# A two-block transformer kernel: compressed attention weights laid out with 32 places per head, rope angles on GpSimd, ada pieces moved, softmax bookkeeping merged

## The chip, the cores and the metric

The kernel runs on one core of one Trainium2 chip. A core has five engines with queues of their own: TensorE (PE: matrix products and flips, which are transposes through the identity), VectorE (DVE), ScalarE (ACT), GpSimd (POOL) and SyncE (SP), which issues nearly all DMAs here. They synchronize by semaphores. The metric is the device time of one execution in microseconds (us); lower is better.

## The reference

All arithmetic is float32; the sequence is 256 tokens (two tiles of 128), the model width 1024. Two layers of a first block are followed by two layers of a second one.

```
first block, per layer:  mod = silu(c) @ w_ada + b_ada              # six vectors of 1024: "modulation"
  proj = modulate(rmsnorm(x)) @ w_in                                # 5856 columns
  q = rmsnorm(q_lat) @ w_uq; kv = rmsnorm(c_kv) @ w_ukv; rope on q and k
  MLA attention (8 heads), stick-breaking attention (8), MoBA attention (8, one block: causal)
  x += gate1 * ((sum of sigmoid-gated projections) @ w_out); x += gate2 * (relu(h @ w_ff1)^2 @ w_ff2)
second block, per layer: proj = rms_norm(x) @ w_in_2
  forgetting attention (4 heads), dilated attention (4 heads, each score weighted by how often it counts),
  NSA attention (8 heads in 2 groups) = gate0 * compressed + gate1 * selected + gate2 * window, where
    k_cmp, v_cmp = gelu(windows @ w1) @ w2                          # 15 compressed positions
    o_c = softmax(q @ k_cmp^T, masked) @ v_cmp                      # weights: 8 heads x 15 per token
  x += rms_norm(mix @ w_out); x += rms_norm((silu(conv(a)) * conv(b)) @ w_down)
```

## The kernel before

**Weights.** They are streamed from HBM in pieces of up to 512 KB through a ring of ten slots (`RAW`), in one order written out by hand (`stream`). SP loads piece u when piece u - 10 has been used by its reader. The large products are made three times in a reduced format: ACT rounds a piece into `high` (`highs`, L1323), DVE subtracts to get the rest, `ring_r` (`split_quarter`, L1747), and PE adds three products (L701). `high` has four slots of its own. The first projection runs in units of four pieces (units 0 to 8 have 464 columns, or fewer). `IN_STEPS` says how many pieces of `w_ada` are put beside each unit. DVE reads those itself: an `ada_step` multiplies the eight rows' share of a piece into an accumulator with two instructions (L1850, L1852), and after four steps PE sums the accumulator over partitions (`modulation(u)`), placed behind a unit by `IN_OUT`.

**Rope angles.** Behind unit 2 (`LATE_AT`) of layer 0, the late parameters are flipped into columns. DVE computes the angles (`late_parameters` from L1991 on: product with the frequencies, reduction by multiples of 2 pi), each instruction waiting for the one before it (`link`). ACT takes the sine (L1453), and DVE waits for it before it goes on with `beside(3)`.

**q stage.** After the projection PE makes q in two units of three pieces (`w_uq`) and k, v in two of one piece (`w_ukv`); between them the stream has a unit of gate columns (marked `later`), whose splits DVE makes ahead of the copies out of the banks. After the last copy DVE ropes q and tells PE, which flips q and k (`turns`).

**Softmax loops.** `softmax_heads` runs on five engines, two heads a job: PE makes scores (step i), DVE adds the mask and takes the row maxima (L1936), scales them (L1942), ACT exponentiates (L1409) with the sums in `rs`, DVE takes reciprocals and multiplies by gates (L1955, L1959, one job later), POOL multiplies (L651), PE flips the weights (L710), ACT copies them to `pT`, PE multiplies by v, DVE copies out. The second block has twelve jobs per layer; between their steps stand those of `compressed(i)`: flips and products that make the compressed k and v (i = 0, 1), their scores (2), the softmax (2 to 4), and at i = 5 the flips of its weights `pc`. PE flips each head's 128 x 15 weights for each token tile alone: sixteen flips into four banks (two heads each), and as two banks are ACT's, PE waits for ACT's copies into `pcT`. `vcm` (the compressed v) and `pcT` have 15 rows in use and zeros below.

Of the kernel before, what the change touches and what calls it, by code (L numbers as in the profile page):

```python
# [12 lines left out]
ALU = mybir.AluOpType  # L13
# [37 lines left out]
CMP_L, CMP_ST, CMP_H = 32, 16, 256  # L51
# [62 lines left out]
def two_blocks(nc, x_in, c_in, positions, w_ada, b_ada, norm1_g, norm2_g, w_in, q_norm_g, w_uq,  # L114
# [5 lines left out]
    with ctx:  # L120
# [38 lines left out]
        stat = sb("stat", [P, 24])  # L159
# [58 lines left out]
        hT = gf[:, HOFF:HOFF + 4 * GRP * NCMP].rearrange("p (a n) -> p a n", a=4)  # L218
        KOFF = HOFF + 4 * GRP * NCMP
        kcT = gf[:, KOFF:KOFF + NCMP]  # L220

        vcm = gf[:, KOFF + 16:KOFF + 16 + GRP * HD].rearrange("p (g d) -> p g d", g=GRP)
# [5 lines left out]
        pc = kf[:, 0:T * NSA * NCMP].rearrange("p (t h n) -> p t h n", t=T, h=NSA)  # L228
        pc2 = kf[:, 240:240 + T * NSA * NCMP].rearrange("p (t h n) -> p t h n", t=T, h=NSA)
        pcs = kf[:, 480:480 + T * NSA].rearrange("p (t h) -> p t h", t=T)  # L230
        pcT = kf[:, 496:496 + NSA * S].rearrange("p (h s) -> p h s", s=S)
# [31 lines left out]
        pos_cast = sem("pos_cast")  # L263
        angles = sem("angles")
# [139 lines left out]
        IN_STEPS = [[2, 2, 2, 4, 4] + [2] * 5, [0, 4, 4, 4] + [2] * 6]  # L404
        IN_OUT = [{2: 4, 3: 5, 5: 6, 6: 7, 8: 8, 10: 9}, {2: 4, 3: 5, 4: 6, 6: 7, 8: 8, 10: 9}]
# [4 lines left out]
        for l in range(LAYERS1):  # L410
# [199 lines left out]
        LATE_AT = 2  # L610
# [4 lines left out]
        def _(pool):  # L615
# [43 lines left out]

            pool.memset(qz[:, :, :], 0.0).then_inc(zeroed, 1)  # L660
            IN_TURN = ((0, 0), (0, 1), (1, 0), (1, 1))
            IN_TURN_TWICE = ((0, 0), (0, 1)) * 2 + ((1, 0), (1, 1)) * 2
            for l in range(LAYERS1):
                rstd_parts(IN_TURN)
                rstd(12, QR)
# [19 lines left out]
        def _(pe):  # L685
# [327 lines left out]
            def softmax_heads(jobs, beside=None, after_scores=None):  # L1013

                pt, out_bank = {}, None
                for i in range(len(jobs) + 3):
# [16 lines left out]
                    if i >= 3:  # L1033
# [103 lines left out]
            for l in range(LAYERS1):  # L1137
# [21 lines left out]
                for _ in range(2):  # L1159
                    linear((for_dve, for_dve), lambda c, t: lat(6 + c)[:, t * P:(t + 1) * P])  # L1160
                quarters = gate_quarters()
# [32 lines left out]
            for l in range(LAYERS2):  # L1194
# [41 lines left out]
                def compressed(i):  # L1236
# [6 lines left out]
                    elif i == 1:  # L1243
# [45 lines left out]
        def _(act):  # L1289
# [110 lines left out]
            def softmax_heads(jobs, beside=None):  # L1400
                for i in range(len(jobs) + 2):
                    if beside is not None:
                        beside(i)
                    if i < len(jobs):
                        for e in range(2):
                            n = (2 * i + e) % NSM
                            seen.more(s_masked)
                            for t, cols in enumerate((slice(0, P), slice(P, 3 * P))):
                                ins = act.activation(sm[:, n, cols], sm[:, n, cols], ACT.Exp, scale=jobs[i]["scale"],  # L1409
# [39 lines left out]
            def late_parameters():  # L1449
                columns_out((2, 3, 4, 5), (104, 104, 120, 120))  # L1450

# [37 lines left out]
            for l in range(LAYERS1):  # L1489
# [20 lines left out]
                for u in range(1 if l else 0, 9):  # L1510
# [9 lines left out]
                    if l == 0 and u == LATE_AT:  # L1520
                        late_parameters()
# [73 lines left out]
            for l in range(LAYERS2):  # L1595
# [28 lines left out]
                def compressed(i):  # L1624
                    if i == 0:
                        b = tile()
                        copy_out(hT[:, :, :], b[:, 0:P].rearrange("p (a n) -> p a n", n=32)[:, :, 0:GRP * NCMP])
                    elif i == 1:
                        b = tile()
                        act.wait_ge(zeroed, 2 + l + 1)  # L1630
# [886 lines left out]
```

## Time and profile before

| | |
|---|---|
| median of 3 runs | 1762.75 us (1761.47 to 1767.28) |
| profiled execution | 1765.69 us; its span 1764.0 us |
| PE, load of PE weights | 96%, 78% of the span |
| DVE, ACT, POOL | 67%, 47%, 7% |
| mean granted clock of PE | 0.988 |
| HBM read, mean rate | 321.0 MB, 183 GB/s |

Busy shares come from one profiled execution. A PE instruction's end is modelled, so the start of the next one says more than the end of the last. The granted clock is a share of 2.4 GHz: 1.00 is full and 0.50 is 1.2 GHz. "<-" names what ended the idle time before an instruction.

### The profile page before, as it was taken

The numbers are of one execution on the slowest core, as the hardware profiler recorded it, in microseconds if no ns is written. First come the engines' busy times: TensorE is split into PE (matmuls) and PEld (weight loads), VectorE is DVE, ScalarE is ACT, GpSimd is POOL, SyncE is SP. The second block draws the span as 40 slices with busy tenths as digits, with TensorE's granted clock in tenths as the row PEclk, the third lists the DMA queues.
The fourth block names the chain that finished last, engine by engine and source line by source line (L and its number), as shares of the span: only waits on it lengthen the run. The fifth ranks groups of instructions, "written<-read, shape, count | busy, mean of one in ns | idle before, by whom it ended". The sixth has DMA issues, their size and how long they took to land. (4 is left out here: it accounts for less than half of the span.)

```text
span 1764.0 us, 24759 instructions
## 1 busy us (share of the span) xinstructions
PE 1697.8 (96%) x9275; PEld 1381.1 (78%) x9275; DVE 1180.5 (67%) x2156; ACT 836.3 (47%) x1473; POOL 125.9 (7%) x271
## 2 busy tenths in 40 slices
PE   6899999999999999999999999999999999999998
PEld 3787676589887796774799878766998787669986
DVE  6787555866866875657745675655788766657885
ACT  3335364355443352652455353464554544645552
POOL 1000011000000000210000010141000100410000
PEclk8999999999999999999999999899999999999999
DMA  9787424557854975326465646604665466036652
GB/s 340 273 292 240 144 82 142 181 190 265 298 177 153 351 265 173 120 96 215 144 217 189 193 143 225 169 1 141 206 183 187 158 215 179 1 121 215 187 184 84
DMA packets 185913, 323.71 MB, mean 184 GB/s; under 512 B 13541, under 2 KB 101185, under 8 KB 185793
## 3 DMA queue, kind: packets, MB, share of 16 engines
q1 hardware_dynamic: 183200, 320.54, 55.8%
q10 hardware_dynamic: 2592, 1.57, 0.3%
q8 instruction: 74, 1.21, 0.3%
q14 instruction: 47, 0.38, 0.1%
HBM read 321.02 MB, written 1.05 MB: 183 GB/s over the span
## 5 line engine op out<-in xcount | busy, mean ns | idle before, releaser
L1747 DVE TENSOR_TENSOR ring_r<-ring,high 128x1024 fp32r<-128x1024 f32 (+3 forms) x382 | 450.6, 1195 | 274.3 <-ACT high L1323 265.8
L1323 ACT ACTIVATE high<-ring 128x1024 fp32r<-128x1024 f32 (+3 forms) x382 | 393.0, 1037 | 483.1 <-PE bank L701 345.7
L701 PE MATMUL bank<-ring_r,featT_r 128*128 128x512 f32 (+3 forms) x864 | 330.5, 383 | 0.0
L701 PE MATMUL bank<-high,featT_r 128*128 128x512 f32 (+3 forms) x680 | 265.8, 391 | 7.2 <-DVE ring_r L1747 4.6
L701 PE MATMUL bank<-featT_r,high 128*128 128x256 f32 x960 | 272.6, 284 | 0.0
L701 PE MATMUL bank<-featT_r,ring_r 128*128 128x256 f32 x960 | 271.6, 283 | 0.0
L701 PE MATMUL bank<-oT_r,high 128*128 128x256 f32 x960 | 271.6, 283 | 0.0
L701 PE MATMUL bank<-high,oT_r 128*128 128x512 f32 (+3 forms) x680 | 258.2, 380 | 0.0
L701 PE MATMUL bank<-high,gates_r 128*128 128x512 f32 x736 | 230.0, 390 | 3.4 <-DVE ring_r L1747 2.6
L701 PEld LDWEIGHTS bank<-featT_r,high 128*128 128x128 f32 x960 | 184.2, 192 | 1.0 <-DVE ring_r L1747 0.7
L701 PEld LDWEIGHTS bank<-oT_r,high 128*128 128x128 f32 x960 | 184.2, 192 | 0.3 <-issue 0.2
L701 PEld LDWEIGHTS bank<-featT_r,ring_r 128*128 128x128 f32 x960 | 184.2, 192 | 0.0
L701 PEld LDWEIGHTS bank<-ring_r,featT_r 128*128 128x128 f32 x864 | 163.9, 190 | 25.6 <-issue 1.5
L701 PE MATMUL bank<-ring_r,gates_r 128*128 128x512 f32 x432 | 168.3, 389 | 0.0
L701 PEld LDWEIGHTS bank<-high,gates_r 128*128 128x128 f32 x736 | 138.2, 188 | 34.4 <-DVE ring_r L1747 4.3
L701 PEld LDWEIGHTS bank<-high,featT_r 128*128 128x128 f32 x680 | 128.0, 188 | 37.3 <-issue 10.8
L701 PEld LDWEIGHTS bank<-high,oT_r 128*128 128x128 f32 x680 | 127.9, 188 | 19.9
L1852 DVE SCALAR_TENSOR_TENSOR ada<-ring,tiny,ada 128x512 f32<-128x512 f32 x154 | 115.4, 750 | 9.8 <-DMA ring<-in_w_ada 5.1
L651 POOL TENSOR_TENSOR sm<-sm,rs 128x128 f32<-128x128 f32 (+1 forms) x160 | 76.6, 510 | 377.0 <-DVEq L1960 377.0
L1409 ACT ACTIVATE sm<-sm,mx 128x128 f32<-128x128 f32 (+1 forms) x160 | 70.8, 443 | 57.6 <-DVE mx L1942 57.5
L701 PEld LDWEIGHTS bank<-ring_r,gates_r 128*128 128x128 f32 x432 | 81.1, 188 | 16.3
L640 POOL TENSOR_SCALAR stat<-stat 128x1 f32<-128x1 f32 x26 | 12.2, 470 | 827.9 <-ACT sm L1341 827.8
(259 smaller groups left out, 2232.9 us busy)
## 6 DMA issues: line engine op xcount, KB each, us to landing
ring<-in_w_ff SPq DMA_DIRECT2D x128, 512.0 KB, 4.8
ring<-in_w_ada SPq DMA_DIRECT2D x96, 512.0 KB, 5.7
ring<-in_w_up SPq DMA_DIRECT2D x176, 256.0 KB, 3.3
ring<-in_w_in SPq DMA_DIRECT2D x64, 464.0 KB, 5.7
ring<-in_w_in SPq DMA_DIRECT2D x48, 512.0 KB, 5.5
ring<-in_w_in SPq DMA_DIRECT2D x48, 474.0 KB, 4.9
ring<-in_w_down SPq DMA_DIRECT2D x44, 512.0 KB, 3.4
ring<-in_w_out SPq DMA_DIRECT2D x24, 512.0 KB, 5.2
```

Source lines behind the costliest of these rows:

```text
L640: pool.tensor_scalar(stat[:, 4 + t:5 + t], stat[:, 2 * t:2 * t + 1], EPS, None, ALU.add).then_inc(pool_chain, 1)
L651: ins = pool.tensor_tensor(sm[:, n, a:z], sm[:, n, a:z], rs[:, n, t:t + 1].to_broadcast([P, z - a]), ALU.mult)
L701: ins = pe.matmul(o, a, b, start=start, stop=stop, skip_group_check=True)
L1323: act.activation(it["high"], it["raw"], ACT.Copy).then_inc(high_ready, 1)
L1409: ins = act.activation(sm[:, n, cols], sm[:, n, cols], ACT.Exp, scale=jobs[i]["scale"], bias=mx[:, n, t:t + 1], accum_out=rs[:, n, t:t + 1])
L1747: dve.tensor_tensor(it["low"], it["raw"], it["high"].bitcast(F32), ALU.subtract).then_inc(low_ready, 1)
L1852: link(dve.scalar_tensor_tensor(out=acc, in0=row, scalar=by, in1=acc, op0=ALU.mult, op1=ALU.add))
```

## The change

Four edits come together.

1. **Compressed weights.** `pc` gets 32 places per head instead of 15 (the rest zero), so that four heads fill 128 columns. One flip per group and token tile, four in all, goes to one bank and one copy. The compressed v is then needed at rows 0, 32, 64 and 96: the hidden rows of v are written four times over (`hT_v`, two more ACT copies), the v product has a 128-column stationary, and ACT writes four copies of 15 rows into `vcm`, one for each block of a head.
2. **Rope angles** are computed on POOL while DVE goes on. ACT takes the sine behind unit 5 (`SINES_AT`); DVE waits for it only ahead of the rope.
3. **Ada pieces.** Units 4 and 5 have two beside them instead of four. The four left over stand behind the two `w_uq` units, with their DVE steps and `modulation(9)` in the q stage; modulations 5 to 8 move by one place.
4. **Softmax.** The scale and the sign go into the masking instruction (minimum instead of maximum), so the scaling of the maxima goes. Reciprocals and gate products are made for both heads at once, and the heads are told to POOL together.

```diff
-        IN_STEPS = [[2, 2, 2, 4, 4] + [2] * 5, [0, 4, 4, 4] + [2] * 6]
-        IN_OUT = [{2: 4, 3: 5, 5: 6, 6: 7, 8: 8, 10: 9}, ...]
+        IN_STEPS = [[2] * 10, [0, 4, 4, 4] + [2] * 6]
+        IN_OUT = [{2: 4, 4: 5, 6: 6, 8: 7, 10: 8}, ...]
...
                 plain(*[cols_piece(w_uq[l], k0, k0 + 2, (UQ_W * u, UQ_W * u + UQ_W)) for k0 in range(0, QR // P, 2)])
+                for _ in range(0 if l else 2):
+                    ada_piece()
...
+            def angles_of_positions():                      # POOL, behind its first rstd_parts
+                pool.wait_ge(pos_ready, 1)
+                for t in range(T):
+                    pool.tensor_scalar(trig[:, 2, 32 * t:32 * t + 24], cst[:, C_INV:C_INV + 24], posc[:, t:t + 1], None, ALU.mult)
+                    link(pool.tensor_scalar(trig[:, 2, 32 * t + 24:32 * t + 32], ...))
+                turnsn, part_of = tiny[:, 16:80], stat[:, 24:88]
+                for a, ahead in ((1, 0.0), (0, 0.25)):
+                    link(pool.tensor_scalar(turnsn, trig[:, 2, :], 1 / TWO_PI, ahead, ALU.mult, ALU.add))
+                    link(pool.tensor_scalar(turnsn, turnsn, ROUNDER, None, ALU.add))
+                    link(pool.tensor_scalar(turnsn, turnsn, -ROUNDER, None, ALU.add))
+                    src = trig[:, 2, :]
+                    for part in (PI_A, PI_B, PI_C):
+                        link(pool.tensor_scalar(part_of, turnsn, part, None, ALU.mult))
+                        link(pool.tensor_tensor(trig[:, a, :], src, part_of, ALU.subtract))
+                        src = trig[:, a, :]
...
-            pool.memset(pcT, 0.0).then_inc(zeroed, 1)
+            pool.memset(cmp_zero, 0.0).then_inc(zeroed, 1)
...
-                pool.memset(vcm, 0.0).then_inc(zeroed, 1)
+                pool.memset(gf[:, GOFF + 512:GOFF + 512 + 2 * GRP * P], 0.0).then_inc(zeroed, 1)
...
-                                mm(out_bank[HD * e:HD * e + HD, 0:S], vcm[:, e, :], pcT[:, h, :], True, False)
+                                g, block = h // 4, h % 4
+                                mm(out_bank[HD * e:HD * e + HD, 0:S], vcm[:, g, block, :], pcT[:, g, :], True, False)
...
-                                mm(b[0:NCMP, HD * (g + 1):HD * (g + 2)], hT[:, 2 + c, g * NCMP:(g + 1) * NCMP],
+                                mm(b[:, HD * (g + 1):HD * (g + 2)], hT_v[:, c, g, :, :].rearrange("p b n -> p (b n)"),
...
-                        for h2 in range(NSA // 2):
-                            b, at_act[0] = claim(for_act)
-                            for e in range(2):
-                                for t in range(T):
-                                    flip(b[0:NCMP, (2 * e + t) * P:(2 * e + t + 1) * P], pc[:, t, 2 * h2 + e, :],
-                                         for_act.full if e and t else None)
+                        b, at_act[0] = claim(for_act)
+                        for q in range(GRP):
+                            for t in range(T):
+                                flip(b[:, (2 * q + t) * P:(2 * q + t + 1) * P], pc_rows[:, t, q, :],
+                                     for_act.full if q and t else None)
...
-                        for h2 in range(NSA // 2):
-                            b = tile()
-                            copy_out(pcT[0:NCMP, 2 * h2:2 * h2 + 2, :], b[0:NCMP, :].rearrange("p (h s) -> p h s", s=S))
+                        b = tile()
+                        copy_out(pcT, b[:, :].rearrange("p (q s) -> p q s", s=S))
...
-                                                               scale=1.0, scalar=-3e38, op0=ALU.add, op1=ALU.max,
+                                                               scale=-j["scale"], scalar=3e38, op0=ALU.add, op1=ALU.min,
...
-                            dve.tensor_scalar(mx[:, n, :], mx[:, n, :], -j["scale"], None, ALU.mult).then_inc(s_masked, 1)
+                            dve.sem_inc(s_masked, 1)
...
+                        if gate0 is None:
+                            dve.reciprocal(pair, pair).then_inc(weights_ready, 2)
+                        else:
+                            link(dve.reciprocal(pair, pair))
+                            g = gn[:, 1, :].rearrange("p (t n) -> p n t", t=T)[:, gate0:gate1 + 1:gate1 - gate0, :]
+                            dve.tensor_tensor(pair, pair, g, ALU.mult).then_inc(weights_ready, 2)
...
+                for _ in range(0 if l else 2):              # DVE, q stage, ahead of the gate unit's splits
+                    ada_step()
                 split_unit()
...
                     read(for_dve, dve.tensor_copy(qmla[:, 1, u * UQ_W:(u + 1) * UQ_W], b[:, 0:UQ_W]))
+                    for _ in range(2 if u == 0 and l == 0 else 0):
+                        ada_step()
...
+                if l == 0:
+                    modulation_out(l, 9)
                 stored(for_dve)
```

## Rows read from the trace of the kernel before

**Rows 1.** The page, part 1: busy time, share of the span, instructions.
```profile
PE 1697.8 (96%) x9275; PEld 1381.1 (78%) x9275; DVE 1180.5 (67%) x2156; ACT 836.3 (47%) x1473; POOL 125.9 (7%) x271
```

**Rows 2.** Windows of 5 us: busy by engine, PEclk, DMA share, GB/s.
```profile
85.00:90.00 5.00, 1.74 (x3) 0.84 (x3) 4.54 (x7) 0.00 (x0) 0.00 (x0) 0.59 0.00 0
...
1145.00:1150.00 5.00, 5.00 (x21) 3.53 (x20) 3.84 (x19) 2.90 (x13) 2.13 (x4) 0.50 0.00 0
```

**Rows 3.** PE in order of time, units 3 and 4: start, us, what.
```profile
73.00 0.47 PE L701 MATMUL bank<-high,featT_r 128*128 128x464 f32 x1 [1.00 <-ACT big L1312]
...
82.96 0.37 PE L701 MATMUL bank<-high,oT_r 128*128 128x464 f32 x1
88.26 2.04 PE L701 MATMUL bank<-ada,cst 128*128 128x512 f32 x2 [4.92 <-DVEq L1855]
89.31 1.38 PE L701 MATMUL bank<-high,featT_r 128*128 128x464 f32 x1
...
92.97 0.37 PE L701 MATMUL bank<-high,oT_r 128*128 128x464 f32 x1
```

**Rows 4.** DVE in order of time, the same stretch.
```profile
75.25 0.64 DVE L2104 COPY big<-bank 128x464 f32<-128x464 f32 x1
...
76.85 0.24 DVE L1997 TENSOR_SCALAR trig<-cst,posc 128x24 f32<-128x24 f32 x1
...
82.66 1.13 DVE L1747 TENSOR_TENSOR ring_r<-ring,high 128x928 fp32r<-128x928 f32 x1 [1.41 <-ACT high L1323]
83.70 1.53 DVE L1852 SCALAR_TENSOR_TENSOR ada<-ring,tiny,ada 128x512 f32<-128x512 f32 x2
```

**Rows 5.** ACT in order of time, the same stretch.
```profile
81.34 0.31 ACT L1453 ACTIVATE cs<-trig 128x128 f32<-128x128 f32 x1 [6.31 <-DVEq L2011]
```

**Rows 6.** DVE and POOL side by side, in order of time.
```profile
1053.42 1.14 DVE L1747 TENSOR_TENSOR ring_r<-ring,high 128x948 fp32r<-128x948 f32 x1
...
1053.68 0.95 POOL L640 TENSOR_SCALAR stat<-stat 128x1 f32<-128x1 f32 x1 [1.63 <-ACT sm L1341]
...
1054.78 0.19 POOL L643 TENSOR_TENSOR stat<-stat 128x1 f32<-128x1 f32 x1
...
1055.05 0.57 POOL L644 TENSOR_TENSOR stat<-stat,half 128x1 f32<-128x1 f32 x1
```

**Rows 7.** The q stage of layer 0: SP, DVE and PE.
```profile
177.23 1.66 SPq L573 DMA_DIRECT2D ring<-in_w_ukv  x2
...
172.05 4.63 DVE L1747 TENSOR_TENSOR ring_r<-ring,high 128x1024 fp32r<-128x1024 f32 x4 [1.18 <-ACT high L1323]
...
186.91 0.56 DVE L2135 COPY big<-bank 128x384 f32<-128x384 f32 x1 [7.18 <-PE bank L701]
...
196.91 1.95 PE L710 MATMUL bank<-cst,big 128*96 128x128 f32 x16 [0.41 <-DVEq L2147]
```

**Rows 8.** PE in order of time, the compressed flips of both last layers.
```profile
1152.24 1.03 PE L710 MATMUL bank<-cst,kvm 128*15 128x128 f32 x8 [0.47 <-ACT pT L1312]
...
1154.44 1.48 PE L701 MATMUL bank<-wide,qz 128*128 128x128 f32 x8
...
1507.29 1.03 PE L710 MATMUL bank<-cst,kvm 128*15 128x128 f32 x8 [1.70 <-ACT pT L1312]
...
1509.49 1.48 PE L701 MATMUL bank<-wide,qz 128*128 128x128 f32 x8
```

**Rows 9.** ACT, the copy of the compressed v in the third layer.
```profile
1133.10 0.25 ACT L1312 ACTIVATE gates<-bank 15x128 f32<-15x128 f32 x1
```

**Rows 10.** PE's loads waiting for POOL, whole span: us in total, times, longest.
```profile
PEld bank L710 <- POOL sm L651: 13.1, 29, 1.2
```

**Rows 11.** Groups by form, the scaling of the maxima: count, busy us, mean ns.
```profile
L1942 DVE TENSOR_SCALAR mx<-mx 128x2 f32<-128x2 f32 x80 | 15.1, 189 | 11.9
```

**Rows 12.** DVE's weighting in the dilated jobs, without and beside POOL.
```profile
1141.03 0.42 DVE L1950 CUSTOM_DVE_ANT_0 sm<-sm,cst 128x256 f32<-128x256 f32 x1
...
1142.27 0.82 DVE L1950 CUSTOM_DVE_ANT_0 sm<-sm,cst 128x256 f32<-128x256 f32 x1
```

More of the change, by code:

```diff
@@ L263, in two_blocks @@
         pos_cast = sem("pos_cast")
+        pos_ready = sem("pos_ready")
         angles = sem("angles")
@@ L1160, in _ @@
                     linear((for_dve, for_dve), lambda c, t: lat(6 + c)[:, t * P:(t + 1) * P])
+                if l == 0:
+                    modulation(9)
                 quarters = gate_quarters()
@@ L1626, in compressed @@
                         b = tile()
-                        copy_out(hT[:, :, :], b[:, 0:P].rearrange("p (a n) -> p a n", n=32)[:, :, 0:GRP * NCMP])
+                        rows = b[:, 0:P].rearrange("p (a n) -> p a n", n=32)[:, :, 0:GRP * NCMP]
+                        act.wait_ge(zeroed, 2 + l + 1)
+                        act.activation(hT[:, :, :], rows[:, 0:2, :], ACT.Copy)
+                        for c in range(2):
+                            v = rows[:, 2 + c, :].rearrange("p (g n) -> p g n", g=GRP)
+                            ins = act.activation(hT_v[:, c, :, :, 0:NCMP],
+                                                 v.unsqueeze(2).to_broadcast([P, GRP, 4, NCMP]), ACT.Copy)
+                        read(ins)
                     elif i == 1:
                         b = tile()
-                        act.wait_ge(zeroed, 2 + l + 1)
                         act.activation(kcT[:, :], b[:, 0:NCMP], ACT.Copy)
-                        copy_out(vcm[0:NCMP, :, :], b[0:NCMP, HD:3 * HD].rearrange("p (g d) -> p g d", g=GRP))
+                        for block in range(4):
+                            at = slice(CMP_P * block, CMP_P * block + NCMP)
+                            ins = act.activation(vcm[at, :, block, :], b[at, HD:3 * HD].rearrange("p (g d) -> p g d", g=GRP), ACT.Copy)
+                        read(ins)
                     elif i == 3:
@@ L1953, in softmax_heads @@
                                                                    accum_out=rs[:, n, t:t + 1])
[L1954 to L1960 removed]
+                        if j["weight"]:
+                            link(ins)
+                        gate0, gate1 = [hd["gate"] for hd in j["heads"]]
+                        if gate0 is None:
[4 more added lines that the diff above has]
+                            dve.tensor_tensor(pair, pair, g, ALU.mult).then_inc(weights_ready, 2)
                     if fill is not None and i - 1 in fill:
@@ L1995, in late_parameters @@
                 dve.sem_inc(for_dve.read, 1)
-                for t in range(T):
-                    dve.tensor_scalar(trig[:, 2, 32 * t:32 * t + 24], cst[:, C_INV:C_INV + 24], posc[:, t:t + 1], None, ALU.mult)
-                    link(dve.tensor_scalar(trig[:, 2, 32 * t + 24:32 * t + 32], cst[:, C_INV + 24:C_INV + 32],
-                                           posc[:, 2 + t:3 + t], None, ALU.mult))
-                turnsn = tiny[:, 16:80]
-                for a, ahead in ((1, 0.0), (0, 0.25)):
-                    link(dve.tensor_scalar(turnsn, trig[:, 2, :], 1 / TWO_PI, ahead, ALU.mult, ALU.add))
-                    link(dve.tensor_scalar(turnsn, turnsn, ROUNDER, None, ALU.add))
-                    link(dve.tensor_scalar(turnsn, turnsn, -ROUNDER, None, ALU.add))
-                    link(dve.scalar_tensor_tensor(out=trig[:, a, :], in0=turnsn, scalar=-PI_A, in1=trig[:, 2, :], op0=ALU.mult, op1=ALU.add))
-                    for part in (PI_B, PI_C):
-                        link(dve.scalar_tensor_tensor(out=trig[:, a, :], in0=turnsn, scalar=-part, in1=trig[:, a, :], op0=ALU.mult, op1=ALU.add))
-                    if ahead:
-                        link(dve.tensor_scalar(trig[:, a, :], trig[:, a, :], TWO_PI * ahead, None, ALU.add))
-                    link(dve.tensor_scalar(trig[:, a, :], trig[:, a, :], PI_SAFE, -PI_SAFE, ALU.min, ALU.max))
-                dve.sem_inc(angles, 1)
+                dve.sem_inc(pos_ready, 1)
                 seen.more(c_exp, 1)
-                seen.more(sines)
             def cast_positions():
@@ L2121, in _ @@
                        .then_inc(scaled, 1)
+                if l == 0:
+                    seen.more(sines)
                 kpe = proj[:, :, QR + KVR:SB0].rearrange("p t (h e) -> p t h e", h=1)
```

53 lines of the change are left out of this document (30 added, 23 removed).

## The prediction

> **What bounds the kernel now.** I read the page first: TensorE (PE) is busy for 96% of the span, VectorE (DVE) for 67%, ScalarE (ACT) for 47%, GpSimd (POOL) for 7% [rows 1]. So in nearly all of the kernel only less PE work, or fewer PE waits, shortens anything. The 2,156 instructions of DVE matter only where PE stands behind one. I then went through PE's waits and through windows of 5 us, looking for places where PE stands or runs slowly. Three of them touch this diff.
>
> The largest is in the first projection of layer 0. From 85 to 90 us PE is busy for 1.74 of 5 us, its clock is granted at 0.59, and the DMA moves nothing [rows 2]. In order of time, unit 3 of the projection runs from 73.00 to its last matmul at 82.96. The next instruction is the modulation product at 88.26, released by DVE's ada sums, and unit 4 starts at 89.31 [rows 3]. DVE's own timeline says why: the rope angles occupy it from 76.85 on, in instructions chained one behind the other. Then it waits for ACT's sine, which starts at 81.34, and only at 82.66 come the splits of unit 4, with one ada step behind each [rows 4, 5].
>
> The second place is the attention of the two last layers. The reader is to see two things: PE at half clock (granted 0.50, the 1.2 GHz level) at its start [rows 2], and the sixteen flips of the compressed weights, in two pairs of banks with ACT's copies between them [rows 8]. The third is POOL's multiplication in the softmax loops, for which PE's weight loads stand 29 times, 13.1 us in all [rows 10].
>
> **Angles and ada pieces (layer 0).** The angle chain leaves DVE, with the wait behind it (5.8 us from 76.85 to 82.66), and goes to POOL; the wait for the sines moves from unit 2 to the rope, some 80 us later; ACT no longer stands 6.31 us for the angles [rows 5]. Units 4 and 5 carry two ada steps instead of four, and modulation 5 comes after unit 4, so nothing stands between units 3 and 4. The four steps left over (pieces, DVE work and one modulation) move behind the two q-projection units.
>
> Is unit 4 then ready at 83.2? Its four splits need ACT's rounded copies. These need the slots that unit 3's pieces leave one by one, and the last is left when unit 4's first matmul has run, as for every other unit in which PE shows no gap. PE takes 10.0 us for a unit (73.00 to 83.17, one matmul pitch of 0.21 behind the last start). DVE needs 4 x 1.13 + 2 x 1.53 + 0.64 = 8.2 us for one [rows 3, 4], so it keeps up. A unit with four ada steps would need 11.2, more than PE's 10.0: that is the other half of today's gap.
> Before, the ninth matmul of unit 4 starts at 92.97 [rows 3]. Without the wait and at full clock it would start at 83.17 + 8 x 0.21 = 84.85. That is 8.1 us, of which the first matmul's 6.1 are waiting and modulation and 2.0 are the slow clock after the gap. The modulation itself (about 0.85 at full clock) is only moved, so 7.2 us.
>
> What comes back in the q stage: the ring has ten slots. Ahead of the gate unit there were six q pieces, now there are ten pieces with the four ada ones. So its first piece takes the slot of the first q piece instead of one long free. In the trace that slot is the one w_ukv took at 177.23 [rows 7]. The gate splits, which ran from 172.05 for 4.63 us [rows 7], slide to about 182 to 187: 177.23 plus a landing of some 3.5 us, and four pieces at PE's pace of 1.3 us. Behind them stand two more ada steps (3.0 us) and the copies from the banks. DVE had 7.18 us idle there [rows 7], and it catches up with PE's last bank at about 194.5. Only modulation 9's read-out, two short chained instructions (some 0.6), and a few tenths of lag stay ahead of the q rope, for which PE waits (196.91) [rows 7]. With PE's own 0.85 for the product I take 1.0, of which 0.85 is counted already. So the sum for this part is **-7.0**. The bound on the bad side is +3 more: the second w_ukv piece is issued at about 185 and needed at about 190.3. If it lands late, or DVE lags by a copy or two, PE waits that long.
>
> **POOL as the new home.** The 19 DVE instructions of the angles become 25 on POOL (a fused multiply and add becomes two), nearly all chained. No row shows POOL on 128x64. Below, a 128x1 operation takes 0.19 with 0.27 from start to start; above, one took 0.95, and it ended with DVE's split that was running beside it [rows 6]. So the chain takes 25 x 0.3 = 7 to 25 x 1.1 = 27 us. DVE runs two-input instructions for 7.6 of 10 us, so about half of the POOL operations meet one: I take 17 us, from 77 to 94. ACT asks for the angles after unit 5, at about 104, and the rope comes later still. It costs nothing; at the upper bound it costs 1 us at most. The Trainium skill (SBUF — State Buffer, Who interferes with whom) says that a DVE instruction with two SBUF inputs and a GpSimd instruction that reads SBUF exclude each other for a whole instruction, whichever came first. The row of 0.95 agrees. By that rule alone the sum would be the same unless DVE is the one that waits, which is a rival below.
>
> **The compressed weights.** Sixteen flips in four banks with four ACT copies become four flips in one bank with one copy. Before, the flips hold PE from 1152.24 to 1154.44, 2.2 us; in the last layer from 1507.29 to 1509.49, again 2.2 [rows 8]. Four flips need a quarter of one bank pair's work, about 0.5 us. So 1.7 us each, and 0.2 to 0.6 more because the wait ahead of them (0.47 and 1.70, for ACT's pT copies [rows 8]) shortens with the DVE instructions that drop out: 2.0 + 2.3 = **-4.3**. Added against it: at the second step of the loop ACT makes four copies of the compressed v instead of one, at some 0.2 each, and two more for the hidden rows. The one copy (0.25 at 1133.10 [rows 9]) is what PE waited for, so PE starts there about 0.45 later. A little later PE waits for POOL anyway, which swallows most of it: +0.4 for both layers, at worst +1.2. The wider stationary of the v product (0.3) lies in that same wait. The memsets stay far ahead of their readers.
>
> **The softmax loops.** The scaling of the maxima goes (80 instructions, 0.19 each [rows 11]), and two reciprocals and two gate products become one each. Merging does not start POOL earlier, since the first head's reciprocal stood there before. Dropping the two scalings on the chain does, by about 0.17 a job, and 0.4 where POOL slowed them. The two jobs of dilated attention save DVE about 1 us each, but behind them DVE waits for PE. The floor is 0 (PE bound everywhere), the ceiling what PE's loads wait for POOL, 13.1 [rows 10]. Most of that is hidden under running matmuls. 1.5 us in each of the last layers and 0.6 in the first ones: **-3.6**.
>
> **Sum:** -7.0 - 4.3 + 0.4 - 3.6 = -14.5 us, on the profiled execution's 1765.7, that is 1751.2. That execution stands 2.9 above the median of the three runs, 1762.75, so the forecast for the median is **1748.3**.
>
> **Rivals.**
> (a) *The loops keep their time.* PE is near its floor in them, and the half clock at their start may last longer than now; 4 us more of it cost 2. Then only the projection and the flips' own work pay: -7.0 - 2 x 1.7 + 2 = -8.4, 1754. For it: PE busy 96%. Against it: 29 waits for POOL.
> (b) *The q stage takes back.* Gate unit and w_ukv late by ring order, PE waits 3 to 4 us: 1752. For it: the slot order above. Against it: 7.18 us of idle DVE.
> (c) *POOL and DVE get in each other's way.* A weighting instruction of DVE, two inputs in SBUF, took 0.82 beside POOL's multiplication and 0.42 without [rows 12], so 25 POOL operations of about 0.3 could add 7 us to DVE over two units with 4 us of slack: PE waits 3 for splits, 1751. Against it: PE has several microseconds of lead in the ring. The rule of the Trainium skill cited above (SBUF — State Buffer, Who interferes with whom) is the one by which this would come about.
> (d) *The gap stays under another name*, because the pieces of unit 4 land late or the ring stalls elsewhere: 5 us of the 7.2 stay, and with half of the rest lost too the sum is about -5, within 0.3%, 1758.
> (e) *Slower than before.* ACT stops at its sine in unit 5 until POOL's chain is done, and the rounding copies of all later units stand behind it. Beyond 27 us of chain each microsecond is one of PE wait, and at 41.5 us (1.7 per operation) the whole gain is gone; at 2.0 the chain ends at 127 instead of 104, 23 us of wait against 14.5 of gain, 1771. Nothing in [rows 6] is as long.
>
> **Chances:** forecast with its own range (1744 to 1752) 0.60, (a) 0.14, (b) and (c) 0.12, a shorter half-clock stretch, which gives 1742, 0.04, (d) 0.06, (e) 0.04. The range that leaves out 2 in 10 runs from 1742 to 1756. A measurement of this kernel can tell about 0.3% (5.3 us) from no change. Forecast, (a), (b), (c) and the short stretch lie beyond that: faster 0.90; same 0.06; slower 0.04.
>
> **What would show it.** Unit 4 starts within 0.3 us of unit 3's end, and no window between 80 and 95 us has a clock below 1.00. POOL's angle chain ends before ACT's sine is asked for. PE's turns behind the q rope start 6.5 to 7.5 us earlier than 196.91. The compressed flips are four, 0.5 us long, followed at once by the next scores. The wait of the loads for POOL falls from 13.1 to about 9. Wrong would make it: a PE wait for ring_r in units 4 to 6, a wait of over 1 us ahead of the q turns, or an attention stretch that stays within 1 us of its length.

## The result, and the profile after

The changed kernel takes 1758.89 us (median of 8 runs, 1756.35 to 1760.03) against 1765.05 of the kernel before on the same chip (8 runs, 1761.47 to 1767.28). The ratio is 0.9966, 95% interval 0.9956 to 0.9976: 6.0 us faster, 4.2 to 7.8. The forecast was 14.5 us faster, 1748.3. That number was counted from the median of three runs, 1762.75; from the eight runs it would be 1750.6. The direction was right; the size was not, and the time lies above the range either way.

Spans aren't compared whole here. Between 358 and 600 us, where nothing differs, the profiled execution of before has 0.2 to 3.5 us more than those of the kernels below, another amount for each, so I compare stretch by stretch: "shift" is the start of the same PE instruction after, less its start before.

The page's part 1 of the changed kernel, then its windows of 5 us (columns as in [rows 2]):

```profile
PE 1693.9 (97%) x9251; PEld 1378.4 (79%) x9251; DVE 1156.1 (66%) x2001; ACT 837.8 (48%) x1477; POOL 141.3 (8%) x296
```
```profile
80.00:85.00 5.00, 5.00 (x26) 4.46 (x25) 3.62 (x5) 2.41 (x3) 4.41 (x8) 1.00 0.86 291
85.00:90.00 5.00, 5.00 (x25) 4.47 (x24) 4.27 (x6) 1.96 (x2) 4.41 (x8) 1.00 0.88 298
```

Where [rows 2] had PE busy for 1.74 of 5 us at a clock of 0.59, it is busy for all 5 at 1.00. PE, POOL and ACT of the changed kernel in order of time, the boundary of units 3 and 4, the first and last of the 25 operations of the angle chain, and the sine:

```profile
82.86 0.37 PE L731 MATMUL bank<-high,oT_r 128*128 128x464 f32 x1
83.07 0.37 PE L731 MATMUL bank<-high,featT_r 128*128 128x464 f32 x1
```
```profile
76.85 0.37 POOL L670 TENSOR_SCALAR trig<-cst,posc 128x24 f32<-128x24 f32 x1 [64.31 <-DVEq L2039]
...
94.36 0.24 POOL L685 TENSOR_SCALAR trig<-trig 128x64 f32<-128x64 f32 x1
```
```profile
107.23 0.31 ACT L1483 ACTIVATE cs<-trig 128x128 f32<-128x128 f32 x1
```

Unit 4 follows unit 3 by one matmul pitch (against 82.96 and 89.31 in [rows 3]). POOL's chain takes 17.8 us and ends some 11 us before ACT, behind unit 5, comes for it. At 170 us the shift is -8.3.

The q stage gives part back. PE, DVE and SP of the changed kernel there (the answers to [rows 7]):

```profile
179.53 5.39 PE L731 MATMUL bank<-ring,gates 128*128 128x512 f32 x12 [0.98 <-DMA ring<-in_w_ukv]
185.35 1.98 PE L731 MATMUL bank<-ring,gates 128*128 128x512 f32 x4 [0.43 <-DVE big L2166]
191.20 1.95 PE L740 MATMUL bank<-cst,big 128*96 128x128 f32 x16 [0.21 <-DVEq L2182]
```
```profile
181.29 3.21 DVE L1892 SCALAR_TENSOR_TENSOR ada<-ring,tiny,ada 128x512 f32<-128x512 f32 x4
184.74 0.56 DVE L2166 COPY big<-bank 128x384 f32<-128x384 f32 x1 [0.24 <-DVE ada L1892]
```
```profile
172.40 4.60 SPq L579 DMA_DIRECT2D ring<-in_w_ukv  x2
```

PE stands for w_ukv (jump of the shift 1.15), then for a bank that DVE empties late, because two ada steps stand before the copy (0.6), then makes modulation 9. The turns start at 191.20 instead of 196.91: the shift has gone from -8.3 to -5.7.

The attention of the last layers (answers to [rows 8, 9]). First PE before the change in the third layer: the product that makes the compressed v, the group of scores behind it, and the compressed scores:

```profile
1131.17 0.62 PE L701 MATMUL bank<-cw,gates 128*15 128x64 f32 x8
1131.72 1.58 PE L701 MATMUL bank<-wide,qz 128*128 128x128 f32 x8
1133.40 3.75 PE L701 MATMUL bank<-gates,qz 128*128 128x15 f32 x32
```

ACT and then PE of the changed kernel there:

```profile
1125.97 1.09 ACT L1672 ACTIVATE kvm<-bank 15x128 f32<-15x128 f32 x4
```
```profile
1124.16 1.10 PE L731 MATMUL bank<-cw,gates 128*128 128x64 f32 x8
1125.10 1.53 PE L731 MATMUL bank<-wide,qz 128*128 128x128 f32 x8
1127.12 4.37 PE L731 MATMUL bank<-gates,qz 128*128 128x15 f32 x32 [0.49 <-ACT kvm L1672]
...
1146.27 0.63 PE L740 MATMUL bank<-cst,kvm 128*128 128x128 f32 x4 [0.92 <-ACT pT L1344]
1146.74 1.48 PE L731 MATMUL bank<-wide,qz 128*128 128x128 f32 x8
```

The flips take 0.47 us instead of 2.20, in the fourth layer 0.46. But PE loses at the first two steps. The product that makes the compressed v, with its 128-column stationary, takes 0.94 us from its start to the next group's, instead of 0.55: 0.39 of PE's own time. The compressed scores then start 2.02 us behind the start of that next group, instead of 1.68: 0.34 more of waiting for ACT's four copies. And from the flips to the output product, eight steps of the loop, nothing is gained. PE of the changed kernel at both ends:

```profile
1146.74 0.60 PE L731 MATMUL bank<-wide,qz 128*128 128x128 f32 x3
...
1176.79 0.70 PE L731 MATMUL bank<-ring,oT 128*128 128x512 f32 x1 [0.53 <-DVE oT L2008]
```

That is 30.05 us. Before, it was 29.94 (1154.44 in [rows 8] to 1184.38). The loads' wait for POOL did not fall either (forecast 13.1 to about 9):

```profile
PEld bank L740 <- POOL sm L657: 14.5, 30, 1.3
```

Over the whole attention of a last layer the shift moves by -0.6 (third) and -1.4 us (fourth). The two executions lost the same to the slow clock there (6.8 and 5.1 us, see the last section), so these two compare like with like.

### The profile page after: what moved, and what is told of

It is laid out like the page before. It is cut to its first block and busy times, and to the rows that moved or that the text cites. A ratio compares the mean times of both kernels' runs of the same rounds, so it can differ in the third digit from the quotient of the medians.

```text
span 1754.8 us, 24642 instructions
## 1 busy us (share of the span) xinstructions
PE 1693.9 (97%) x9251; PEld 1378.4 (79%) x9251; DVE 1156.1 (66%) x2001; ACT 837.8 (48%) x1477; POOL 141.3 (8%) x296
## 3 DMA queue, kind: packets, MB, share of 16 engines
HBM read 321.02 MB, written 1.05 MB: 184 GB/s over the span
## 5 line engine op out<-in xcount | busy, mean ns | idle before, releaser
L657 POOL TENSOR_TENSOR sm<-sm,rs 128x128 f32<-128x128 f32 (+1 forms) x160 | 75.9, 507 | 377.3 <-DVE rs L1999 354.2
L646 POOL TENSOR_SCALAR stat<-stat 128x1 f32<-128x1 f32 x26 | 12.4, 479 | 828.3 <-ACT sm L1373 828.2
```

What stands on the lines that cost most here:

```text
L646: pool.tensor_scalar(stat[:, 4 + t:5 + t], stat[:, 2 * t:2 * t + 1], EPS, None, ALU.add).then_inc(pool_chain, 1)
L657: ins = pool.tensor_tensor(sm[:, n, a:z], sm[:, n, a:z], rs[:, n, t:t + 1].to_broadcast([P, z - a]), ALU.mult)
```

## The experiments

All are timed in 5 rounds beside the kernel before on the same chip. "Stretch" is the 29.94 us above, 29.92 to 30.16 in both last layers of every kernel that leaves the loops as they were; it is the sharpest measure of the loops. The other measure is the shift.

**The parts, one by one, on the kernel before.** e1 has the edits of the angles and of the ada pieces, e2 only the angles, e3 only the compressed weights, e4 only the softmax.

> The kernel before with the angles on POOL and the ada pieces moved, nothing else. Theory from the two traces: PE is 8.3 us earlier when the q stage begins, and the q stage gives back 2.6 (w_ukv landing late 1.15, DVE behind its ada steps 0.6, modulation 9 and its read-out on the path 0.9), so 5.7 us faster than before. My prediction had 7.0 for this part. Rival: the whole measured gain of 6 us is the gap, and the attention edits bring nothing together; then this kernel alone gives 6 or more.

> The kernel before with only the angles on POOL and the sine behind unit 5; units 4 and 5 keep four ada steps and the q stage is as before. If the prediction's working is right, a unit with four steps needs 11.2 us of DVE against PE's 10.0, so about 1 to 2.5 us of PE wait stay in units 4 and 5, but nothing is given back in the q stage: 5 to 7 us faster than before. Rival: the move of the ada pieces was needed for the gain; then PE waits 4 us or more for splits in these units, and this gives under 3.

> The kernel before with only the compressed weights at 32 places per head. Theory from the traces: four flips save 1.76 us in each of the two last layers, the longer hidden-row and value copies of ACT cost PE 0.35 and 0.38 at the first two steps, and up to 0.75 more at step 3, so 1.0 to 2.5 us faster in all. The prediction had 3.9 in all (4.3 less 0.4). If the ACT copies cost nothing in this kernel, 3.5.

> The kernel before with only the softmax edits (scale folded in, reciprocals and gates of a pair merged, both heads told at once). Theory from the traces: POOL's first multiplication of a job starts at the same place relative to the scores (0.17 us behind them against 0.23), since a semaphore increment and a wait stand where the scaling stood; no change, within 1 us. The prediction had 3.6 us faster. Rival: telling both heads at once delays the first head, and it is up to 1 us slower.

| | ratio, 95% interval | us | shift, 60 to 170 us | q stage |
|---|---|---|---|---|
| e1 angles + ada pieces | 0.9958 (0.9946 to 0.9971) | -7.4 | -8.3 | +2.3 |
| e2 angles alone | 0.9959 (0.9946 to 0.9973) | -7.2 | -7.25 | 0.0 |
| e3 compressed alone | 0.9987 (0.9979 to 0.9996) | -2.3 | | |
| e4 softmax alone | 0.9997 (0.9988 to 1.0006) | -0.5 | | |
| e9 ada pieces alone (below) | 0.9967 (0.9955 to 0.9978) | -5.8 | -7.7 | +2.1 |

By the times the front alone is worth the whole gain of the changed kernel. By the shifts it is worth 5.6 us, the last two layers' attention 2.0, and that of the first two layers takes 0.75 back. e2 says that moving the ada pieces adds nothing: 1.05 us in the projection, paid back twice in the q stage. e3 keeps the attention within -1.1 to +0.1 us of its length per layer, 0.9 us gained in both together, against 2.3 by the times; its flips are 0.46 us long. e4's stretches are 30.05 and 30.41, those of before 29.94 and 29.93: no gain at all, as its theory said.

**The changed kernel again, and three variants of it.**

> The changed kernel itself once more, beside the variants of this call. The single edits gave 7.4 (angles and ada pieces), 2.3 (compressed weights) and 0.5 us (softmax); if they add, the whole change is 10 us faster than before. Rival: they do not add, because each was measured with an error of one to two microseconds and the traces give 5.7 + 2.0 at most; then this gives 6 to 8 again.

Measured 0.9969 (0.9956 to 0.9981), 5.5 us faster. The parts sum to some 10, with an error of about 3; the whole gives 5.5 to 6 twice. By shifts the sum is -8.2 + 2.8 in front and -1.5 in both last layers (-1.7 and +0.2), so the rival, that they don't add to 10, fits better.

e6 has no ada steps and no modulation 9 in the q stage; of its edit, the order of the projection:

```diff
-        IN_STEPS = [[2] * 10, ...]
-        IN_OUT = [{2: 4, 4: 5, 6: 6, 8: 7, 10: 8}, ...]
+        IN_STEPS = [[2, 2, 2, 3, 3, 3, 3, 2, 2, 2], ...]
+        IN_OUT = [{2: 4, 3: 5, 5: 6, 6: 7, 8: 8, 10: 9}, ...]
```

> The changed kernel with the four ada pieces left in the projection, three beside each of units 4 to 7 instead of two beside each and four in the q stage; modulation 9 is made behind the last unit as before. Theory: the q stage's loss of 2.6 us goes (the one of the moved pieces, the late w_ukv and modulation 9), DVE needs 9.7 us a unit against PE's 10.0 and keeps up, one modulation of 0.8 comes back: 1.8 us faster than the changed kernel. Rival: DMA or DVE falls behind in units 4 to 7 (three more pieces of 512 KB), and it is the same or slower.

Measured 0.9979 (0.9970 to 0.9988), 3.7 us faster than before: a miss, slower than the changed kernel. The q stage gave nothing back, as expected (0.0), but the projection gains 4.85 instead of 8.2. PE of e6 shows why:

```profile
86.23 1.10 PE L729 MATMUL bank<-ada,cst 128*128 128x512 f32 x2 [1.88 <-DVEq L1891]
```

With three steps beside unit 4, the eighth ada step (the last that modulation 5 needs) stands behind the third of the four splits instead of the second, and modulation 5 was put behind unit 3 again. PE waits for it. That is the first sign that the gap is a matter of where a modulation stands.

```diff
-                softmax_heads(second_jobs, compressed)                        # PE
+                softmax_heads(second_jobs, lambda i: compressed(i) if i not in (1, 2) else None,
+                              lambda i: compressed(i) if i in (1, 2) else None)   # behind the scores
```
(DVE's part of step 2 is put behind the masks of its step in the same way.)

> The changed kernel with PE's products of the compressed k and v (step 1) and their scores (step 2) put behind the scores of the same step, so that ACT's longer copies run under those. Theory: PE waits for ACT's copies at these two places, 0.75 us more in each layer than before the change, and 0.45 more at step 3; with the scores in between the waits go, and the kernel is 1.5 to 3 us faster than the changed one. Rival: the time is bound by the chain of DVE and POOL at the start of the loop, and PE waits for it instead; then within 0.5.

Measured 0.9955 (0.9943 to 0.9968): 7.9 us faster than before, 2.4 more than e5 on the same chip. The error of each of the two times is about 2 us. The third and fourth layers have shifts of -2.6 and -1.8 instead of -1.7 and +0.2; in the third both executions lost 5.1 us to the slow clock, but in the fourth e7 lost 5.1 and e5 6.8, so there 1.7 of the 2.0 may be the clock's. PE no longer stands at the product of the compressed scores:

```profile
1130.92 0.84 PE L731 MATMUL bank<-gates,qz 128*128 128x15 f32 x6
```

So the wait for ACT's longer copies did cost PE time, 0.9 us in the layer that can be compared. The v product still takes 0.95 us from start to start in e7: that part of the loss is PE's own and stays.

```diff
                     link(pool.tensor_scalar(turnsn, turnsn, -ROUNDER, None, ALU.add))
+                    for _ in range(20):
+                        link(pool.tensor_scalar(part_of, turnsn, 1.0, None, ALU.mult))
```

> The changed kernel with 40 more operations of 128x64 in POOL's chain of 25 (copies of a part into itself, results unused). At the 0.71 us per operation that the changed kernel shows, the chain ends at 77 + 46 = 123 us, while ACT comes for the angles at 106. Theory of the prediction: beyond the point at which ACT asks, each microsecond is one of ACT standing and, after PE's lead in the ring (3 to 5 us), one of PE: 11 to 16 us slower than the changed kernel. If ACT's wait were hidden, no change.

Measured 1.0020 (1.0011 to 1.0029): 3.5 us slower than before, 9 slower than the changed kernel, where 11 to 16 were expected. ACT, PE and a window of e8:

```profile
118.14 0.31 ACT L1485 ACTIVATE cs<-trig 128x128 f32<-128x128 f32 x1 [11.32 <-POOLq L688]
```
```profile
120.62 0.73 PE L733 MATMUL bank<-high,featT_r 128*128 128x464 f32 x1 [5.91 <-DVE ring_r L1789]
```

```profile
120.00:125.00 5.00, 4.38 (x11) 3.81 (x12) 4.82 (x7) 2.35 (x4) 0.00 (x0) 0.50 0.00 0
```

The 65 operations took 0.64 us each from start to start, not 0.71 (once DVE runs dry behind ACT's wait, POOL's operations follow each other by 0.45 us), so the chain ended at 118. ACT stood for 11.3 us, and PE for 5.9: PE's lead covered the rest. Behind the wait PE ran at 0.50, as the window shows, which brings the shift against the changed kernel from 5.6 to 8. The mechanism of rival (e) is real, but it sets in later than at the 27 us stated there: ACT came for the angles 30 us after the chain's start (118.14 - 11.32 - 76.85), and PE's lead covered 5.4 us more.

**The gap: number of steps, or place of a modulation?**

> The kernel before with only the ada pieces moved; the angles stay on DVE behind unit 2. Theory now (the angle chain alone makes the gap, the extra ada steps of unit 4 are covered by PE's lead): the gap of some 6 us stays but for what two DVE steps fewer save (at most 3 us), and the q stage gives back 2.6, so between 1 us faster and 2 us slower than before. Theory of the prediction (four ada steps in a unit are the other half of the gap): 3 us of the gap go, and with the q stage paid back about 0 to 1 us faster.

Both theories missed: 5.8 us faster by time, and the projection gains 7.7 with the angle chain still on DVE. DVE's chain and the wait behind it are there as in [rows 4, 5], only PE hardly stands behind them. With the ada pieces e9 also moves modulation 5 behind unit 4 (PE of e9):

```profile
83.59 0.45 PE L703 MATMUL bank<-high,featT_r 128*128 128x464 f32 x1 [0.59 <-DVE ring_r L1751]
```

The next kernel moves modulation 5 in the kernel before, and for its sake the second group of four ada steps from unit 5 to unit 6. Up to unit 4 modulation 5's place is the only difference:

```diff
-        IN_STEPS = [[2, 2, 2, 4, 4] + [2] * 5, ...]
-        IN_OUT = [{2: 4, 3: 5, 5: 6, 6: 7, 8: 8, 10: 9}, ...]
+        IN_STEPS = [[2, 2, 2, 4, 2, 4] + [2] * 4, ...]
+        IN_OUT = [{2: 4, 4: 5, 5: 6, 6: 7, 8: 8, 10: 9}, ...]
```

> The kernel before, angles on DVE, with modulation 5 behind unit 4 instead of unit 3; since its accumulator is overwritten by the 13th ada step, the second group of four steps stands beside unit 6 instead of unit 5. Nothing is moved to the q stage, and the steps in all are the same. Theory A: the gap is PE standing at modulation 5, whose last ada step lies behind the angle chain and two splits; the splits alone would come in time: the gap shrinks to about 0.5 us, 6 to 7.5 us faster than before. Theory B (the prediction's): unit 5's four ada steps make DVE's unit longer than PE's and that is half of the gap; then 3 us or so stay and 3 to 4 are gained.

Measured 0.9975 (0.9966 to 0.9983), 4.4 us faster, less than the 6 to 7.5 of theory A and near the 3 to 4 of theory B. The trace decides between them: the shift is -6.05 from 60 to 170 us, 0.0 in the q stage. PE and then DVE of e13:

```profile
83.86 0.45 PE L701 MATMUL bank<-high,featT_r 128*128 128x464 f32 x1 [0.59 <-DVE ring_r L1747]
```
```profile
82.58 1.13 DVE L1747 TENSOR_TENSOR ring_r<-ring,high 128x928 fp32r<-128x928 f32 x1 [1.41 <-ACT high L1323]
83.62 1.53 DVE L1852 SCALAR_TENSOR_TENSOR ada<-ring,tiny,ada 128x512 f32<-128x512 f32 x2
```

Unit 4 has four ada steps and its first split comes as late as before (82.58 against 82.66), and PE stands for 0.6 us. Before, PE stood at modulation 5, which needs the ada steps behind the second split [rows 3]. Theory A holds: PE stood at the modulation, not for unit 4's splits, and the number of steps in unit 4 did not make the gap. The gap took two things together, the chain ahead of the modulation's ada steps and the modulation's place ahead of unit 4. e2 removes only the first: modulation 5 stays behind unit 3, units 4 and 5 keep four steps, and PE of e2 shows no wait there:

```profile
83.92 1.02 PE L726 MATMUL bank<-ada,cst 128*128 128x512 f32 x2
```

Any of three edits takes the gap away.

**The softmax loops.** In e11 POOL multiplies 136 of each head's 384 columns; the other weights stay without their division and gate.

> The changed kernel, in which POOL multiplies only 8 of the 256 columns of the second token tile of every head in the softmax loops (so the weights of that tile stay without their division and gate); the number of instructions and all waits are as they are. It measures what an earlier end of POOL's job is worth. Theory: PE's flips wait for POOL in every second or third step, 14.5 us on the loads and 6.3 us on the matmuls in the changed kernel; POOL's job becomes about 0.5 us shorter a job for 80 jobs, and 5 to 10 us are gained. Rival (PE is at its floor in the loops): within 1.5 us of the changed kernel.

Measured 0.9917 (0.9904 to 0.9931): 14.6 us faster than before, 8 to 9 more than the changed kernel. POOL's line falls from 75.9 to 43.0 us over 40 jobs, and the stretch from 30.05 to 27.67. POOL's line, then PE's two ends in e11:

```profile
L657 POOL TENSOR_TENSOR sm<-sm,rs 128x128 f32<-128x128 f32 (+1 forms) x160 | 43.0, 302 | 398.5 <-DVE rs L1999 366.7 <-DVE rs L2003 31.9
```
```profile
1145.70 0.60 PE L731 MATMUL bank<-wide,qz 128*128 128x128 f32 x3
...
1173.37 0.70 PE L731 MATMUL bank<-ring,oT 128*128 128x512 f32 x1 [0.53 <-DVE oT L2008]
```

So PE is not at its floor in these loops; the chain through DVE, ACT and POOL sets them. Why then did the shorter DVE work bring nothing? One step of DVE in the kernel before, in which POOL does not slow the scalings, and in the changed one:

```profile
1161.72 0.29 DVE L1936 CUSTOM_DVE_ANT_0 sm<-bank,cst 128x128 f32<-128x128 f32 x1
...
1162.51 0.17 DVE L1942 TENSOR_SCALAR mx<-mx 128x2 f32<-128x2 f32 x1
1162.59 0.29 DVE L1936 CUSTOM_DVE_ANT_0 sm<-bank,cst 128x128 f32<-128x128 f32 x1
...
1163.46 0.16 DVE L1955 RECIPROCAL rs<-rs 128x2 f32<-128x2 f32 x1
```
```profile
1154.20 0.29 DVE L1976 CUSTOM_DVE_ANT_0 sm<-bank,cst 128x128 f32<-128x128 f32 x1 [0.97 <-PE bank L731]
...
1155.13 0.29 DVE L1976 CUSTOM_DVE_ANT_0 sm<-bank,cst 128x128 f32<-128x128 f32 x1 [0.28 <-DVE mx L1976]
...
1156.09 0.18 DVE L2001 RECIPROCAL rs<-rs 128x4 f32<-128x4 f32 x1 [0.31 <-ACT sm L1441]
```

The scaling cost 0.08 from start to start, not its duration of 0.19. Where it stood, DVE's queue now makes two increments behind the wait. Head to head takes 0.93 instead of 0.87 and mask to reciprocal 0.96 instead of 0.87. POOL starts 2.42 us after the step's first mask (1156.62) instead of 2.23 (1163.95). Where POOL slowed a scaling before (0.40 us instead of 0.17 in such a step), it was 2.45. e12 shortens just this on the changed kernel:

```diff
-                            link(ins)
-                            dve.sem_inc(for_dve.read, 1)
-                            dve.sem_inc(s_masked, 1)
+                            ins.then_inc(s_masked, 1)          # the mask tells ACT itself
+                            seen.more(s_masked)                # DVE waits for the same semaphore
+                            dve.sem_inc(for_dve.read, 1)
```

> The changed kernel with the second masking instruction of a head telling ACT itself (its own semaphore is also the one that DVE waits for), instead of a link and two increments by DVE's queue. Theory: in the changed kernel 0.28 to 0.31 us stand between one head's mask and the next instruction where the scaling stood 0.23 before; with this ACT starts its exponential 0.05 to 0.15 earlier. If the loops hang on the chain mask, exponential, reciprocal, POOL, up to 3 us faster over 40 jobs; if they hang on PE, within 1 us.

Measured 0.9932 (0.9919 to 0.9945): 12.0 us faster than before, about twice the changed kernel's gain and more than the at most 3 us expected on top of it. DVE and POOL of e12, the same step:

```profile
1155.49 0.29 DVE L1976 CUSTOM_DVE_ANT_0 sm<-bank,cst 128x128 f32<-128x128 f32 x1 [0.98 <-PE bank L731]
...
1156.32 0.29 DVE L1976 CUSTOM_DVE_ANT_0 sm<-bank,cst 128x128 f32<-128x128 f32 x1 [0.19 <-DVE mx L1976]
...
1157.18 0.18 DVE L2001 RECIPROCAL rs<-rs 128x4 f32<-128x4 f32 x1 [0.22 <-ACT sm L1441]
```
```profile
1157.72 1.33 POOL L657 TENSOR_TENSOR sm<-sm,rs 128x128 f32<-128x128 f32 x3 [1.56 <-DVE rs L2003]
```

Now 0.83, 0.86 and 2.23; ACT's first exponential starts 0.68 us behind the mask, against 0.84 in the changed kernel and 1.00 before. The stretch is 29.47 in both layers. The loops of the first layers gain too (shifts in their attention from +0.14 and +0.61 to -0.40 and -0.17). By such shifts e12 is some 3.5 us ahead of the changed kernel, by the times 6; the same edit on e10 gives 2.7 by the times (e14 below). So 6 is likely too high, and the difference of the measures stays open.

> The kernel of e12 with reciprocals and gate products made for each head by itself, and each head told to POOL alone, as before the change (the scale stays folded in). Theory: in the changed kernel the mask of a step is followed by POOL's multiplication after 2.42 us, before it was 2.23; if the merging costs (two waits ahead of it, POOL told for both at once), this is up to 1 us faster than e12, the stretch of eight steps 0.1 to 0.3 shorter than 29.47; if the shorter DVE work pays, it is as much longer.

0.9941 (0.9927 to 0.9955), e12 within error; its stretches are 29.47 and 29.20. So one of two stretches is 0.27 us shorter without the merging, and the times show nothing: whether merging the pair costs a little stays open.

**Together.** e10 is the changed kernel without the move of the ada pieces and with e7's order; e14 adds e12's edit; e15 makes the same edit in the stick-breaking loops.

> The changed kernel without the move of the ada pieces (units 4 and 5 have four, the q stage has none, as before) and with the compressed products behind the scores of their steps. Theory: 7.2 us from the angles alone, 1.7 from the flips and 2.8 from the products placed behind the scores: 11 to 12 us faster than before. If the parts do not add (as the changed kernel's own parts seemed not to), 8 to 9.

> The kernel of e10 (angles on POOL, compressed weights, softmax edits, compressed products behind the scores, no ada pieces moved) with the mask telling ACT itself, as in e12. e10 was 9.5 us faster than before, and the telling is worth 2.5 to 4 us by the stretches of the traces and some 6 by the times: 12 to 15 us faster than before.

> As e14, and in the stick-breaking loops too the mask instruction tells ACT itself instead of a link and two increments. Eight heads in each of two layers; if ACT starts 0.15 us earlier per head and that chain sets the loop, up to 2 us faster than e14; if PE or ACT itself sets it, within 0.5.

e10: 0.9945 (0.9932 to 0.9957), 9.7 us. e14: 0.9930 (0.9918 to 0.9942), 1752.11 us, 12.4 us faster than before. e15: 0.9928 (0.9916 to 0.9940), 1751.98 us: no gain in the stick loops beyond the error, which at about 2 us is as large as the most that was expected; what bounds them isn't shown. e14 and e15 beat both kernels. e10 fell short of its 11 to 12: once more the parts, each with an error of 1 to 2 us, promised more than their sum.

## Why the prediction missed, by its own steps

**The gap.** Its size was right (shift -8.3, of which -8.2 since 60 us, against 7.2 and 0.85 of modulation), and so were unit 4's start and the clock. Its explanation was wrong: "a unit with four ada steps would need 11.2, more than PE's 10.0: that is the other half of today's gap". e13 keeps four steps in unit 4 and the chain on DVE, and the gap is 0.6 us; e2 keeps four in both units and the modulation's place, and there is none. [Rows 3] had said where to look: PE's idle time ended at the modulation product. I read that row and then booked the gap to DVE's load.

**POOL as the new home.** 17 us forecast, 17.8 measured, ended at 94.6 against 94. DVE's splits beside it took 1.11 to 1.17 us against 1.12 without; rival (c) did not happen.

**What the q stage takes back.** The step that failed is "I take 1.0": 2.6 came, rival (b)'s mechanism at half its price. The bad-side bound named the cause (w_ukv late, DVE behind by a copy), and I gave it no weight in the sum.

**The compressed weights.** The flips' own 1.7 per layer is right (1.73). What failed is "which swallows most of it: +0.4 for both layers", and that the wider stationary of the v product "lies in that same wait": in the third layer it cost PE 0.39 of its own time ahead of the wait, ACT's copies 0.34, and nothing swallowed these 0.73. The wait ahead of the flips was to shorten in both layers: it did in the fourth (1.70 to 1.19 us) but grew in the third (0.47 to 0.92). -3.9 was forecast; e3 gives -2.3 by the times (error 1.5) and -0.9 by its shifts, the changed kernel's shifts -2.0 for both layers with the softmax edits in them.

**The softmax loops.** The term of -3.6 measured -0.5 with an error of 1.6, and +0.11 to +0.48 us in the stretches. I took the scaling's duration for its cost on the chain, though its start-to-start time was 0.08, and didn't cost the wait and the increments that came to stand bare. Rival (a) had this outcome ("only the projection and the flips' own work pay", 1754) but for a wrong reason: e11 shows that PE has at least 2.4 us of slack in a stretch of 30.

From these rows: 1.4 (front: 1.6 in the q stage less 0.2 that the gap gave beyond the forecast) + 1.6 to 1.9 (compressed) + 3.1 to 3.6 (softmax) = 6.1 to 6.9 of the 8.5 us between forecast and result. By e3's own shifts the compressed term is 3.0 and the sum 7.5 to 8.0. The rest is within the error of the times.

## What to carry to other kernels

When an engine stands, look at the instruction at which it stands and move that one: three edits removed this gap, and the cheapest moved one small product and the load of four pieces by a unit. In a chain of short instructions count start to start, with waits and semaphore increments, not busy time; an instruction that lies between a wait and the next costs less than its duration, and what replaces it may cost as much. Two edits that each remove the same wait don't add, so the second is worth only what it costs elsewhere.

## What the runs showed of the hardware

- Letting the instruction raise the semaphore itself, instead of DVE's queue behind a wait, brought the consumer forward by 0.16 us (mask to exponential 0.84 to 0.68) and POOL's start by 0.19 (2.42 to 2.23). In the whole kernel that is 6 us by the times and 3.5 by shifts between e12 and the changed kernel, and 2.7 by the times between e14 and e10.
- The same attention code loses between 3.4 and 6.8 us per layer to the slow clock (one minus the granted clock, summed over 36 us from its start), in one direction in one execution and in the other in the next: the kernel before and the changed kernel 6.8 and 5.1 us in the third and fourth layer, the same kernel in e5 5.1 and 6.8. Its fourth layer, first in the changed kernel, then in e5:

```profile
1480.00:1490.00 10.00, 9.52 (x56) 8.60 (x56) 5.84 (x33) 4.95 (x22) 1.90 (x4) 0.75 0.61 175
1490.00:1500.00 10.00, 8.80 (x48) 6.22 (x48) 6.79 (x34) 7.25 (x27) 5.24 (x12) 0.74 0.00 1
```
```profile
1480.00:1490.00 10.00, 9.51 (x66) 8.59 (x65) 4.95 (x30) 4.96 (x23) 1.90 (x4) 0.82 0.99 235
1490.00:1500.00 10.00, 9.98 (x38) 7.45 (x37) 7.22 (x34) 5.86 (x21) 3.88 (x8) 0.50 0.02 8
```

  So a shift of 1.7 us over one layer in one trace says nothing; the stretch at full clock behind it is the measure.
- POOL's operation of 128x64 took 0.24 to 1.38 us beside DVE's two-input instructions, while the splits kept their length (1.11 to 1.17 us). The Trainium skill (SBUF — State Buffer, Who interferes with whom) says such a pair excludes each other whichever came first; here the rows show POOL as the one that waits. DVE and POOL of the changed kernel, starting together:

```profile
79.46 1.12 DVE L1787 TENSOR_TENSOR ring_r<-ring,high 128x928 fp32r<-128x928 f32 x1 [1.32 <-ACT high L1355]
```
```profile
79.46 1.37 POOL L676 TENSOR_SCALAR tiny<-tiny 128x64 f32<-128x64 f32 x1
```
